# Turning the keys in blocks of 32 by 32 on VectorE and placing them by transfers within SBUF, in a layer on eight cores

## The chip, the cores and the metric

The kernel runs on the eight cores of one Trainium2 chip, and each core computes the same program on its own part of the data. A core has TensorE (PE in the profile), VectorE (DVE), ScalarE (ACT), GpSimd (POOL) and SyncE (SP), which only issues transfers here. The metric is the device time in microseconds of the slowest core, taken as the median of several runs.

## The reference

One layer of a streaming encoder: an HGRN2 mixer (a linear recurrence with a matrix state of 128 by 128 for each of 8 heads), then a SwiGLU channel mixer, each behind an RMS norm. What matters here is how the state ahead of a core's tokens comes about:

```
h = _rmsnorm(x, norm_mix[layer])
q, f, i, g = jnp.split(h @ w_in, [nk, 2 * nk, 2 * nk + HG_HEADS * HG_DV], axis=-1)
fg = lb + (1.0 - lb) * jax.nn.sigmoid(f.astype(F32))
k = 1.0 - fg
logf = jnp.log(fg)
...
new_state = jnp.swapaxes(jnp.exp(g_last), 2, 3) * state + jnp.einsum(
    'bhsd,bhsv->bhdv', k * jnp.exp(g_last - G), v)
```

The prompt has 2048 tokens and the running stream 64 more; D is 1024 and all data is float32. Products of matrices are made of three matmuls each, from a high and a low part of both operands (`three`).

## The kernel before, in words

A core owns 264 tokens (TB). For the tokens ahead of them it doesn't pass a state along: it computes the decayed keys of up to 1784 earlier tokens again, laid out in seven blocks of 256 (14 tiles of 128, padded with zeros), and multiplies them with the normed frames of those tokens ("key sums", M).

**The gates.** `forget` makes f for 128 features of a group of tokens at a time; such a product is called gate J here, and there are 40: eight blocks of features for each of five groups. The first three groups (J 0 to 23) are one block of 256 columns wide, the last two (J 24 to 39) two blocks, 512 columns. A gate is 24 matmuls on TensorE into one of five banks (F_BANK). Behind it run, for each gate: `normed` on VectorE (times the norm's factor), `sigmoid` on ScalarE, `decay` on VectorE (an add-and-multiply, then one scan of 256 columns or two), and `decayed_keys` on GpSimd (differences of the scan, into k_dec). "Slot J" is the pass J of the loop over the gates on an engine; in slot J VectorE does `normed(J)` and `decay(J - 1)`.

**Turning.** The keys are made with the features along the partitions, but the key sums want tokens there. `turn_keys` (L505) turns each tile of 128 by 128 on TensorE into a bank of T_BANK, 112 in all, some gates later by the table of `turned_after`; the last three gates are turned among the first units (LATE_TURNS). `keep_keys_turned` on ScalarE (L964) moves each of them out of the bank into `kraw`, times the token's norm factor rstd_col. That factor comes from `square_frames`, `column_ln` and `column_exp` on ScalarE. `lay_factors` lays it on a diagonal (diag, L926), and `spread_factors` on TensorE (L475) spreads it over a row for `normed`; it stands behind the gates of SPREAD_AFTER, and TensorE waits there for diag.

**The wide groups' data.** For groups 3 and 4, `x_wide_high` (ScalarE, L900) and `x_wide_low` (VectorE, L1275) part eight tiles of x into a high and a low half. There is one buffer of each, so they follow the previous group's last gate tile by tile (in slots 22 and 30).

**The key sums.** Behind the gates come 49 units, seven products of seven token tiles (a Strassen-like scheme: sums and differences of quarters, `combine_keys`, `combine_frames`), each 12 matmuls of 512 columns. `keys_high`, `keys_low`, `frames_high` and `frames_low` make the halves of their operands; `keep_sums` and `add_sums` take the results out of the banks. Then the core's own tokens, the recurrence and the channel mixer follow, which the change leaves as they are.

**Queues.** The order on each engine is written out by hand by the tables (SQUARE_IN, FACTORS_IN, LAY_IN, COMBINE_KEYS_IN and so on). SyncE issues all loads; GpSimd issues eight copies of carried data at gate 7.

Of the kernel before, what the change touches and what calls it, by code (L numbers as in the profile page):

```python
# [21 lines left out]
P = 128  # L22
# [39 lines left out]
T_BANK = (4, 7)  # L62
# [34 lines left out]
def turned_after(J):  # L97

    return {KT * SINGLES - 1: 19, KT * SINGLES: 21, KT * SINGLES + 1: 22, KT * SINGLES + 2: 23}.get(J, J - 5 if J < KT * SINGLES else J - 3)


def kept_after(J):

    return J if J < 3 or J >= 23 else J + 2 if J < 20 else min(J + 1, 22)


LATE_TURNS = {0: GATES - 3, 2: GATES - 2, 4: GATES - 1}
# [8 lines left out]
FIRST_COMBINED_IN = {GATES - 6: 0, GATES - 5: 1, GATES - 4: 2, GATES - 3: 3}  # L116
COMBINE_KEYS_IN = {6: ((1, 0),), 7: ((1, 1),), 11: ((1, 2),), 12: ((1, 3), (2, 0)), 13: ((2, 1), (2, 3)), 14: ((2, 2),),
                   19: ((3, 0),), 20: ((3, 1),), 21: ((3, 2),), 26: ((3, 3),)}
HIGH_PAIR_IN, LOW_PAIR_IN = {2: 0, 4: 1, 5: 2, 6: 3}, {4: 0, 5: 1, 6: 2, 7: 3}
# [57 lines left out]
def hybrid_layer(nc, x_pre, x_own, x_tok, w_all, small, state_in, y_t, state_mid, state_end,  # L177
# [24 lines left out]
    region_k_end = top[0]  # L202
    region_m = top[0]
# [5 lines left out]
    k_dec, region_raw_end = place("k_dec", [P, 4, WIDE])  # L209
# [43 lines left out]
    x_wide_hi = then("x_wide_hi", [P, KT, WIDE], F32R, start=region_m + 4 * (2 * KT * TB // 2 - 4 * WIDE), end=region_m + half_m)  # L253
    x_wide_lo = then("x_wide_lo", [P, KT, WIDE], F32R, start=region_m + half_m + 4 * (2 * KT * TB // 2 - 4 * WIDE), end=region_m_end)
# [87 lines left out]
    t_done, t_kept, kt_hi_ready, kt_lo_ready = sem("t_done"), sem("t_kept"), sem("kt_hi_ready"), sem("kt_lo_ready")  # L342
# [50 lines left out]
    def turned_here(J):  # L393

        return range(max(turned_after(J - 1) + 1, 0), turned_after(J) + 1)
# [56 lines left out]
    with nc.Block() as block:  # L452

        @block.tensor
        def _(pe):
# [43 lines left out]
            def turn_keys(J):  # L499

                pe.wait_ge(k_dec_ready, 2 * J + 2)
                if J >= 2:
                    pe.wait_ge(t_kept, J - 1)
                for i in range(len(tiles_of(J // KT))):
                    mm = pe.transpose(bank[T_BANK[J % 2]][:, tile(i)], k_dec[:, J % 4, tile(i)], ident[:])  # L505
                mm.then_inc(t_done, 1)

            def sums_bank_free(n, d):
# [6 lines left out]
                elif n == 1:  # L515
                    pe.wait_ge(t_kept, GATES)
# [31 lines left out]
            for i in range(WARM):  # L548
                pe.matmul(bank[T_BANK[0]][:, 0:P], ones[:], ones[:], start=True, stop=True)
            for J in range(GATES):  # L550
                g, m = divmod(J, KT)
                forget(g, m)
                if J in SPREAD_AFTER:
                    spread_factors(SPREAD_AFTER.index(J))
                for turned in turned_here(J):
                    if turned == 0:
                        pe.wait_ge(pool_const, 2)
                    turn_keys(turned)
            for u in range(UNITS):
                key_sums(u)  # L560
                if u in LATE_TURNS:
                    turn_keys(LATE_TURNS[u])
# [290 lines left out]
        def _(act):  # L853
# [99 lines left out]
            def keep_keys_turned(J):  # L953

                g, m = divmod(J, KT)
                half, at = m // 4, m % 4 * P
                act.wait_ge(t_done, J + 1)
                if m == 0:
                    act.wait_ge(factor_ready, blocks_of(g)[-1] + 1)
                if J == GATES - KT:  # L960

                    act.wait_ge(x_lo_ready, GATES)
                for i, t in enumerate(tiles_of(g)):
                    op = act_fn(kraw[:, 1 - half, t, at:at + P], bank[T_BANK[J % 2]][:, i * P:(i + 1) * P], ACT.Copy, scale=rstd_col[:, t:t + 1])  # L964
                op.then_inc(t_kept, 1)

            def keys_high(n, p):

                if n == 0:
                    act.wait_ge(t_kept, KT * SINGLES + 4)  # L970
                    act.wait_ge(f_done, GATES - KT + p + 1)
                else:
# [28 lines left out]
            def keep_sums(n, d):  # L1001
# [3 lines left out]
                if n == 2:  # L1005
                    act_fn(to, bank[M_BANK[0][d]][:], ACT.Copy, scale=gmix[:, d:d + 1]).then_inc(m_kept, 1)
                else:
                    act_fn(to, bank[M_BANK[M_SET[n]][d]][:], ACT.Copy).then_inc(m_kept, 1)
# [30 lines left out]
            for J in range(GATES):  # L1039
# [27 lines left out]
            for u in range(UNITS):  # L1067
                n, t = unit(u)
                frames_high(u + AHEAD)
                if u in LATE_TURNS:  # L1070
                    keep_keys_turned(LATE_TURNS[u])
                if pair_in_step(u):
                    keys_high(*pair_in_step(u))
                if OWN_X_AT <= u < OWN_X_AT + KT // 2:
# [168 lines left out]
        def _(dve):  # L1243
# [62 lines left out]

            def keys_low(n, p):
# [15 lines left out]
            def combine_frames(u):  # L1323
# [6 lines left out]
                elif n == 1 and t == 4:  # L1330
                    dve.wait_ge(t_done, GATES)
# [14 lines left out]
            def combine_keys(c, p):  # L1346

                if c == 0:
                    dve.wait_ge(t_kept, KT * (SINGLES + 1))
                    nc.vector.tensor_tensor(raw_keys(0, 1, p), raw_keys(0, 1, p), raw_keys(0, 0, p), ALU.subtract).then_inc(keys_combined, 1)  # L1350
                elif c == 1:
                    dve.wait_ge(kt_lo_ready, PAIRS + p + 1)
                    dve.wait_ge(t_kept, GATES)
# [21 lines left out]
            def add_sums(n, d):  # L1375
# [4 lines left out]
                nc.vector.tensor_tensor(to, bank[M_BANK[M_SET[n]][d]][:], to, ALU.add).then_inc(m_added, 1)  # L1380
# [28 lines left out]
            for J in range(GATES):  # L1409
# [577 lines left out]
```

## Time and profile before

| | |
|---|---|
| median of three runs | 684.94 us (684.9 to 685.62) |
| the profiled execution's own time | 686.05 us |
| span of the slowest core in it (core 2) | 684.3 us |
| spans of the other cores | 679.3 to 683.1 us |
| mean granted clock of the cores | 0.997 to 1.000 |
| TensorE busy | 672.4 us, 98% |
| VectorE busy | 452.8 us, 66% |
| ScalarE busy | 380.7 us, 56% |
| GpSimd busy | 111.1 us, 16% |

The profile is one execution on one core, with times from the start of its span. Its own time is that of the run in which it was taken; the span leaves out what lies before the first and behind the last instruction. The shares hold for the whole span: the gates and the first units, which the change touches, lie in the first 200 us.

### The profile page before, as it was taken

How to read it: one execution, taken by the hardware profiler on the slowest of the kernel's cores; microseconds unless marked ns; L12 is line 12 of the kernel's file. 1: busy time of each engine (PE TensorE's matmuls, PEld its weight loads, DVE VectorE, ACT ScalarE, POOL GpSimd, SP SyncE). 2: the span in 40 equal slices, each digit the busy share in tenths (PEclk: the TensorE clock that was granted, in tenths of full speed). 3: DMA queues.
4: the chain of work that ended last, by engine and by line, in shares of the span. 5: the costliest groups of instructions: out<-in, count | busy, mean ns of one | idle time of the engine just before them, and what ended most of it. 6: DMA issues, size and time to landing. Idle time of an engine off the chain costs nothing.

```text
span 684.3 us, 11890 instructions; the slowest of 8 cores (679.3 to 684.3 us)
## 1 busy us (share of the span) xinstructions
PE 672.4 (98%) x4716; PEld 627.6 (92%) x4716; DVE 452.8 (66%) x680; ACT 380.7 (56%) x653; POOL 111.1 (16%) x185
## 2 busy tenths in 40 slices
PE   7899989999999999999999999999999999999998
PEld 7899978888888888888999999999999999999998
DVE  3577844485888786779678787529757666665442
ACT  5879774663466555448596532477675444444331
POOL 1034422222440000004000000000312222221000
PEclk9999999999999999999999999999999999999999
DMA  8829555000027333584443225316557555555660
GB/s 222 271 85 225 125 176 163 1 1 0 16 78 207 101 108 95 152 270 157 130 154 124 93 93 186 128 58 231 172 165 229 190 178 178 181 171 169 188 203 32
DMA packets 34951, 97.62 MB, mean 143 GB/s; under 512 B 3808, under 2 KB 8928, under 8 KB 34336
## 3 DMA queue, kind: packets, MB, share of 16 engines
q1 hardware_dynamic: 34320, 94.76, 44.6%
q0 software_dynamic: 576, 2.10, 1.3%
q8 instruction: 37, 0.61, 0.4%
q14 instruction: 18, 0.15, 0.1%
HBM read 94.46 MB, written 3.18 MB: 143 GB/s over the span
## 4 chain that ended last, share of the span: by engine, by line
PE 90%; DVE 3%; ACT 2%; DMA 2%; issue 1%; POOL 1%; SPq 1%; DVEq 0%; ACTq 0%
PE bank L457 26%; PE bank L459 26%; PE bank L458 26%; PE bank L623 4%; DMA xt<-x_tok 2%; PE bank L608 2%; PE bank L505 2%; PE bank L723 1%; PE bank L763 1%; DVE cum L1300 1%; PE bank L746 1%; DVE wf_lo L1247 1%; SPq L1810 1%; PE bank L732 1%; DVE x_pre_lo L1268 1%
## 5 line engine op out<-in xcount | busy, mean ns | idle before, releaser
L870 ACT ACTIVATE w_hi<-w_raw 128x1024 fp32r<-128x1024 f32 (+1 forms) x108 | 112.0, 1042 | 135.2 <-PE bank L459 105.4
L1253 DVE TENSOR_TENSOR w_lo<-w_raw,w_hi 128x1024 fp32r<-128x1024 f32 (+1 forms) x108 | 129.7, 1204 | 77.9 <-ACT w_hi L870 77.5
L457 PE MATMUL bank<-h_hi,w_hi 128*128 128x264 f32 x352 | 100.2, 285 | 0.5 <-DVE h_lo L1674 0.5
L458 PE MATMUL bank<-h_lo,w_hi 128*128 128x264 f32 x352 | 99.8, 283 | 0.0
L459 PE MATMUL bank<-h_hi,w_lo 128*128 128x264 f32 x352 | 99.7, 283 | 0.0
L457 PEld LDWEIGHTS bank<-h_hi,w_hi 128*128 128x128 f32 x352 | 66.3, 188 | 0.7 <-DVE h_lo L1674 0.7
L458 PEld LDWEIGHTS bank<-h_lo,w_hi 128*128 128x128 f32 x352 | 66.3, 188 | 0.0
L459 PEld LDWEIGHTS bank<-h_hi,w_lo 128*128 128x128 f32 x352 | 66.0, 188 | 0.0
L457 PE MATMUL bank<-x_pre_hi,wf_hi 128*128 128x256 f32 x192 | 56.8, 296 | 4.3 <-DVE x_pre_lo L1268 2.3
L457 PE MATMUL bank<-x_hi,w_hi 128*128 128x264 f32 x192 | 55.1, 287 | 0.0
L458 PE MATMUL bank<-x_lo,w_hi 128*128 128x264 f32 x192 | 54.4, 283 | 0.0
L459 PE MATMUL bank<-x_hi,w_lo 128*128 128x264 f32 x192 | 54.4, 283 | 0.0
L458 PE MATMUL bank<-x_pre_lo,wf_hi 128*128 128x256 f32 x192 | 54.3, 283 | 0.0
L459 PE MATMUL bank<-x_pre_hi,wf_lo 128*128 128x256 f32 x192 | 54.3, 283 | 0.0
L457 PE MATMUL bank<-x_wide_hi,wf_hi 128*128 128x512 f32 x128 | 51.4, 401 | 0.0
L951 ACT ACTIVATE fn<-fn 128x256 f32<-128x256 f32 (+1 forms) x40 | 20.1, 503 | 54.8 <-DVE fn L1289 54.8
L1289 DVE TENSOR_TENSOR fn<-bank,rstd_pre 128x256 f32<-128x256 f32 (+1 forms) x40 | 21.2, 530 | 44.4 <-PE bank L459 33.5
L457 PE MATMUL bank<-a_hi,w_hi 128*128 128x264 f32 x176 | 50.1, 285 | 0.0
L459 PE MATMUL bank<-x_wide_hi,wf_lo 128*128 128x512 f32 x128 | 50.1, 391 | 0.0
L459 PE MATMUL bank<-a_hi,w_lo 128*128 128x264 f32 x176 | 50.0, 284 | 0.0
L458 PE MATMUL bank<-x_wide_lo,wf_hi 128*128 128x512 f32 x128 | 49.9, 390 | 0.0
L458 PE MATMUL bank<-a_lo,w_hi 128*128 128x264 f32 x176 | 49.7, 282 | 0.0
(226 smaller groups left out, 1796.0 us busy)
## 6 DMA issues: line engine op xcount, KB each, us to landing
w_raw<-w_all SPq DMA_DIRECT2D x100, 512.0 KB, 4.0
xk_raw<-x_tok SPq DMA_DIRECT2D x63, 256.0 KB, 3.6
xt<-x_tok SPq DMA_DIRECT2D x14, 512.0 KB, 8.7
w_stage<-w_all SPq DMA_DIRECT2D x8, 512.0 KB, 9.5
x_wide_raw<-x_pre SPq DMA_DIRECT2D x8, 512.0 KB, 7.6
w_raw<-w_all SPq DMA_DIRECT2D x8, 384.0 KB, 3.9
x_raw<-x_pre SPq DMA_DIRECT2D x2, 1024.0 KB, 8.0
x_own_raw<-x_own SPq DMA_DIRECT2D x1, 1056.0 KB, 8.5
```

Of the source, the lines that this page charges most:

```text
L457: pe.matmul(out, sta_hi, mov_hi, start=start, stop=False, skip_group_check=loose)
L458: pe.matmul(out, sta_hi, mov_lo, start=False, stop=False, skip_group_check=loose)
L459: return pe.matmul(out, sta_lo, mov_hi, start=False, stop=stop, skip_group_check=loose)
L505: mm = pe.transpose(bank[T_BANK[J % 2]][:, tile(i)], k_dec[:, J % 4, tile(i)], ident[:])
L608: mm = pe.matmul(bank[(J + 1) % OWN_BANKS][:, S_AT:S_AT + P], m_sum[:, dt, tile(m)], w_raw[:, (P_I + m) % RING, tile(dt)], start=False, st ...
L623: mm = pe.matmul(bank[G_BANK[m % 2]][:, 0:TB], lo if part == 2 else hi, x_lo[:, i] if part == 1 else x_hi[:, i], start=i == 0 and part == ...
L723: mm = pe.matmul(bank[U_BANK[c][half]][:, tile(s)], kh_tok[p0:p0 + n, g, tile(h)], v_tok[p0:p0 + n, g, tile(h)], start=True, stop=True)
L732: pe.matmul(unit_sums(u), ones[:], by_unit(osq, u), start=True, stop=True).then_inc(onorm_done, 1)
L870: act_fn(w_hi[:, i % RING, 0:cols], w_raw[:, i % RING, 0:cols], ACT.Copy).then_inc(w_hi_ready, 1)
L951: act_fn(to, to, ACT.Sigmoid).then_inc(sig_ready, 1)
L1253: nc.vector.tensor_tensor(w_lo[:, i % RING, 0:cols], w_raw[:, i % RING, 0:cols], w_hi[:, i % RING, 0:cols].bitcast(F32), ALU.subtract).the ...
L1289: nc.vector.tensor_tensor(fn[:, J % 2, 0:w], bank[F_BANK[J % len(F_BANK)]][:, 0:w], rows, ALU.mult).then_inc(fn_ready, 1)
```

## The change

No key is turned on TensorE any more. VectorE's new `turn_keys(J)` turns k_dec in blocks of 32 by 32 into `turned`, two slots after the gate. For each half of a group's eight gates (a "batch", ten of them) sixteen transfers within SBUF, each from 32 partitions to 32 others and 32 KB (256 wide) or 64 KB (512 wide), put the blocks in their place in `kraw`: eight are issued by SyncE (L1916 of the changed kernel) and eight by ScalarE (L979), by the table MOVE_IN. `scale_keys` on ScalarE (L964) then multiplies `kraw` by rstd_col in place, a tile of 512 columns at a time, 28 in all, by SCALE_IN and SCALE_IN_UNIT. The features lie in another order within a half, so the sums are taken out of the banks in that order (`in_bank_order`, `bank_sums`).

`turned` holds two batches for the first three groups and one for the wide ones, so the turn of a batch's first gate waits until an earlier batch has landed: for batches 2 to 5 the one but last, for batches 6 to 9 the last (for batch 6 both). k_dec has two buffers in place of four, with one of its own for the last gate. Around the last gates VectorE's order changes, GpSimd's carried copies move to gate 26, and SyncE's loads stand between the batches.

```diff
+def batch(B):
+    g, half = divmod(B, 2)
+    return tiles_of(g), half, KT * g + 4 * half + 3
+def turned_place(B):
+    return 8 * (B % 2) if B < 2 * SINGLES else 0
+SCALE_IN = {7: ((0, 0),), 8: ((0, 1),), 11: ((1, 0),), 12: ((1, 1),), 15: ((2, 0),), 16: ((2, 1),), 19: ((3, 0),), 20: ((3, 1),),
+            24: ((4, 0), (4, 1)), 27: ((5, 0), (5, 1)), 31: ((6, 0), (6, 1)), 32: ((6, 2), (6, 3)), 35: ((7, 0), (7, 1)), 36: ((7, 2), (7, 3)),
+            39: ((8, 0), (8, 1))}
+MOVE_IN = {6: 0, 10: 1, 14: 2, 18: 3, 22: 4, 26: 5, 30: 6, 34: 7, 38: 8}
+SCALE_IN_UNIT = {0: ((8, 2), (8, 3)), 5: ((9, 0), (9, 1), (9, 2), (9, 3))}
...
-                for turned in turned_here(J):
-                    if turned == 0:
-                        pe.wait_ge(pool_const, 2)
-                    turn_keys(turned)
...
+            def scale_keys(B, i):
+                tiles, half, _ = batch(B)
+                if i == 0:
+                    act.wait_ge(keys_moved[B % 2], moved_count(B))
+                    act.wait_ge(factor_ready, blocks_of(B // 2)[-1] + 1)
+                to = kraw[:, 1 - half, tiles[i]]
+                op = act_fn(to, to, ACT.Copy, scale=rstd_col[:, tiles[i]:tiles[i] + 1])
...
+            def move_keys(B):
+                tiles, half, last = batch(B)
+                q = turned_place(B)
+                act.wait_ge(keys_turned, last + 1)
...
+                for j in range(2, 4):
+                    for i in range(4):
+                        src = turned[32 * i:32 * i + 32, q + j:q + 4 * len(tiles):4].rearrange("p t m a -> p t (m a)")
+                        to = kraw[32 * j:32 * j + 32, 1 - half, tiles.start:tiles.stop, P * i:P * i + P]
+                        act.dma_start(to, src).then_inc(keys_moved[B % 2], 16)
...
-                for upto in range(kept_after(J - 1) + 1, kept_after(J) + 1):
-                    for turned in turned_here(upto):
-                        keep_keys_turned(turned)
                 for i in x_behind_slot(J):
                     x_wide_high(g + 1 - SINGLES, i)
+                for B, i in SCALE_IN.get(J, ()):
+                    scale_keys(B, i)
+                if J in MOVE_IN:
+                    move_keys(MOVE_IN[J])
...
+            def turn_keys(J):
+                B, first = J // 4, J % 4 == 0
+                q = turned_place(B)
+                dve.wait_ge(k_dec_ready, 2 * J + 2)
+                if first and B == 2 * SINGLES:
+                    dve.wait_ge(keys_moved[0], moved_count(B - 2))
+                    dve.wait_ge(keys_moved[1], moved_count(B - 1))
+                elif first and B > 2 * SINGLES:
+                    dve.wait_ge(keys_moved[(B - 1) % 2], moved_count(B - 1))
+                elif first and B >= 2:
+                    dve.wait_ge(keys_moved[B % 2], moved_count(B - 2))
+                blocks = decayed(J).rearrange("p (q b) -> p q b", b=32)
+                nc.vector.transpose(turned[:, q:q + gate_width(J) // 32, J % 4], blocks).then_inc(keys_turned, 1)
...
-                if J >= 1:
+                if 1 <= J < GATES - 1:
                     decay(J - 1)
+                if J >= 2:
+                    turn_keys(J - 2)
                 for i in x_behind_slot(J):
                     x_wide_low(g + 1 - SINGLES, i)
...
-                if g == GATE_GROUPS - 1 and m >= KT - AHEAD:
-                    frames_low(m - (KT - AHEAD))
+                if J == GATES - 2:
+                    frames_low(1)
+                    decay(J)
+                elif J == GATES - 3:
+                    frames_low(0)
+            turn_keys(GATES - 2)
+            dve.wait_ge(keys_turned, GATES - 1)
+            frames_low(2)
             decay(GATES - 1)
...
-                if J == KT - 1:
+                if J == KT * SINGLES + 2:
...
+            move_keys(0)
+            load_x_wide(0, 1)
+            load_frames_whole(6)
+            load_frames_whole(7)
+            move_keys(1)
```

Three places show how the order moves. The first is ScalarE's queue around gate 6. Before, the eviction of turned keys stands behind the diag (`kraw<-bank`; fn is the gate's buffer, rstd_col the tokens' factors):

```order
L917 ACT_TABLE_LOAD
L917 ACTIVATE rstd_col<-rstd_col 128x2 [waits col_ln]
L926 ACTIVATE diag<-ident,rstd_col 128x128 [waits norm_done,factor_ready]
L926 ACTIVATE diag<-ident,rstd_col 128x128
L964 ACTIVATE kraw<-bank,rstd_col 128x128 [waits t_done]
L964 ACTIVATE kraw<-bank,rstd_col 128x128
L951 ACT_TABLE_LOAD
L951 ACTIVATE fn<-fn 128x256 [waits fn_ready]
```

Now the same place holds the eight issues of batch 0, and the first scale waits for the batch behind the next sigmoid:

```order
L921 ACT_TABLE_LOAD
L921 ACTIVATE rstd_col<-rstd_col 128x2 [waits col_ln]
L930 ACTIVATE diag<-ident,rstd_col 128x128 [waits norm_done,factor_ready]
L930 ACTIVATE diag<-ident,rstd_col 128x128
L979 DMA kraw<-turned 32x2x128 [waits keys_turned]
L979 DMA kraw<-turned 32x2x128 x7
L955 ACT_TABLE_LOAD
L955 ACTIVATE fn<-fn 128x256 [waits fn_ready]
L964 ACTIVATE kraw<-kraw,rstd_col 128x512 [waits factor_ready,keys_moved_even]
```

The eight issues now stand between the diag and the sigmoid; two evictions are gone, and one scale has come.

The second place is ScalarE's queue in slot 30, where the last group's x is parted, in the changed kernel (before, an eviction of four tiles stood ahead of the first of these rows, and the next sigmoid behind the last x_wide_hi):

```order
L904 ACTIVATE x_wide_hi<-x_wide_raw_88,consts 128x512 [waits x_freed,x_wide_loaded_second] x4
L904 ACTIVATE x_wide_hi<-x_wide_raw_87,consts 128x512 [waits x_freed,x_wide_loaded_first] x3
L904 ACTIVATE x_wide_hi<-x_wide_raw_87,consts 128x512 [waits f_done,x_wide_loaded_first]
L979 DMA kraw<-turned 32x4x128 [waits keys_turned]
L979 DMA kraw<-turned 32x4x128 x7
L955 ACTIVATE fn<-fn 128x512 [waits fn_ready]
L964 ACTIVATE kraw<-kraw,rstd_col 128x512 [waits factor_ready,keys_moved_even]
```

The issues of batch 6 have come in behind the last x_wide_hi, which waits for the end of gate 31 (f_done).

The third place is VectorE's queue in the same slot, in the changed kernel; the row of the turn is new, and before, x_wide_lo followed the scans directly:

```order
L1319 SCALAR_TENSOR_TENSOR cum<-fn,carry,zeros 128x256 [waits carry_ready,f_ready]
L1321 SCALAR_TENSOR_TENSOR cum<-fn,cum,zeros 128x256 [waits scanned_half]
L1337 STREAM_TRANSPOSE turned<-k_dec 128x16x32 [waits keys_moved_even,k_dec_ready]
L1292 SCALAR_TENSOR_TENSOR x_wide_lo<-x_wide_raw_88,consts,x_wide_hi 128x512 [waits x_hi_ready] x4
L1292 SCALAR_TENSOR_TENSOR x_wide_lo<-x_wide_raw_87,consts,x_wide_hi 128x512 [waits x_hi_ready] x4
L1306 TENSOR_TENSOR fn<-bank,rstd_pre 128x512 [waits scan_ready,f_done]
```

The turn, which waits for the landing of batch 6 (keys_moved_even), now stands ahead of the eight x_wide_lo of gate 32.

## Rows read from the trace of the kernel before

**Rows 1.** the page's chain of waits, by engine

```profile
PE 90%; DVE 3%; ACT 2%; DMA 2%; issue 1%; POOL 1%; SPq 1%; DVEq 0%; ACTq 0%
```

**Rows 2.** groups of instructions, 0 to 330 us: busy us, mean ns | idle before

```profile
L505 PE MATMUL bank<-ident,k_dec 128*128 128x128 f32 x112 | 18.8, 276 | 1.2 <-POOL k_dec L1751 1.2
```

**Rows 3.** chain of waits, gate 31 and first units: start us, us, what

```profile
144.54 0.44 PE bank L505 x4
...
191.92 0.44 PE bank L505 x4
195.14 0.44 PE bank L505 x4
```

**Rows 4.** busy us of PE, PEld, DVE, ACT, POOL; granted clock; DMA share; GB/s

```profile
45.30:91.00 45.70, 43.18 (x360) 42.29 (x358) 32.68 (x60) 39.40 (x90) 20.57 (x58) 1.00 0.74 181
92.20:96.50 4.30, 4.30 (x30) 4.30 (x29) 2.28 (x4) 3.72 (x10) 0.88 (x3) 0.72 0.48 194
138.81:144.73 5.92, 5.92 (x31) 4.89 (x29) 5.54 (x9) 5.79 (x12) 1.77 (x3) 1.00 0.00 0
```

**Rows 5.** groups of instructions of ACT, 45.30 to 91.00 us

```profile
L964 ACT ACTIVATE kraw<-bank,rstd_col 128x128 f32<-128x128 f32 x28 | 8.6, 358 | 3.1 <-PE bank L505 3.1
L951 ACT ACTIVATE fn<-fn 128x256 f32<-128x256 f32 x15 | 6.3, 417 | 3.5 <-DVE fn L1289 3.4
```

**Rows 6.** timeline of ACT, gate 6 and after

```profile
48.90 0.69 ACT L926 ACTIVATE diag<-ident,rstd_col 128x128 f32<-128x128 f32 x2
49.50 0.60 ACT L964 ACTIVATE kraw<-bank,rstd_col 128x128 f32<-128x128 f32 x2
50.12 1.28 ACT L951 ACT_TABLE_LOAD   x1
...
54.29 1.05 ACT L905 ACTIVATE xt<-xt 128x1024 f32<-128x1024 f32 x1
```

**Rows 7.** timeline of DMA issues of SP: start us, us, count

```profile
111.44 2.82 SPq L1857 DMA_DIRECT2D xk_raw<-x_tok  x6
```

**Rows 8.** DMA issues of the first 210 us: count, KB each, median us to landing

```profile
xt<-x_tok SPq DMA_DIRECT2D x14, 512.0 KB, 8.7
...
consts<-small SPq DMA_DIRECT2D x1, 17.0 KB, 2.2
```

**Rows 9.** timeline of PE at 91 us, and the chain of waits behind it

```profile
91.01 1.10 PE L475 MATMUL bank<-diag,ones 128*128 128x256 f32 x2 [2.10 <-ACT diag L926]
...
92.54 0.21 PE bank L457
95.04 0.12 PE bank L458
```

**Rows 10.** timelines of ACT and DVE in gate 30: start us, us, instruction

```profile
140.48 5.01 ACT L900 ACTIVATE x_wide_hi<-x_wide_raw,consts 128x512 fp32r<-128x512 f32 x8
...
138.83 0.54 DVE L1295 TENSOR_SCALAR fn<-fn,oml,lb 128x512 f32<-128x512 f32 x1
...
140.19 0.75 DVE L1304 TENSOR_TENSOR_SCAN cum<-fn,cum,zeros 128x256 f32<-128x256 f32 x1
141.25 6.13 DVE L1275 SCALAR_TENSOR_TENSOR x_wide_lo<-x_wide_raw,consts,x_wide_hi 128x512 fp32r<-128x512 f32 x8 [0.31 <-ACT x_wide_hi L900]
```

**Rows 11.** groups of instructions, first 330 us, of ACT

```profile
L999 ACT ACTIVATE xk_hi<-xk_raw 128x512 fp32r<-128x512 f32 x21 | 13.2, 634 | 13.9 <-PE bank L459 13.9
```

**Rows 12.** timeline of DVE, two slots of group 0

```profile
39.62 0.42 DVE L1289 TENSOR_TENSOR fn<-bank,rstd_pre 128x256 f32<-128x256 f32 x1
...
42.24 0.42 DVE L1289 TENSOR_TENSOR fn<-bank,rstd_pre 128x256 f32<-128x256 f32 x1
```

**Rows 13.** timelines of ACT and DVE around gate 38 and the first units

```profile
186.77 0.64 ACT L951 ACTIVATE fn<-fn 128x512 f32<-128x512 f32 x1 [2.81 <-DVE fn L1289]
...
188.68 1.20 DVE L1313 TENSOR_TENSOR kt_lo_even<-kraw,kt_hi_even 128x1024 fp32r<-128x1024 f32 x1
189.80 0.69 DVE L1321 TENSOR_TENSOR xk_lo<-xk_raw,xk_hi 128x512 fp32r<-128x512 f32 x1
```

More of the change, by code:

```diff
@@ L61 @@
 NORM_BANK, OWN_NORM_BANK = 3, 7
-T_BANK = (4, 7)
+WARM_BANK = 4
 M_BANK = ((3, 5, 6, 1), (4, 7, 0, 2))
@@ L202, in hybrid_layer @@
     region_k_end = top[0]
+    k_dec, _ = place("k_dec", [P, 2, WIDE], offset=region_k_end - 2 * 4 * WIDE)
     region_m = top[0]
@@ L208, in hybrid_layer @@
     cum, _ = place("cum", [P, 2, WIDE])
-    k_dec, region_raw_end = place("k_dec", [P, 4, WIDE])
+    turned, region_raw_end = place("turned", [P, 4 * 4, 4, 32])
     xsq, _ = place("xsq", [P, 2, TB])
@@ L391, in keys_combined_count, with moved_count, decayed, in_bank_order @@
         return combined_order.index((c, p)) + 1
-    def turned_here(J):
-        return range(max(turned_after(J - 1) + 1, 0), turned_after(J) + 1)
+    def moved_count(B):
+        return 16 * 16 * (B // 2 + 1)
+    def decayed(J):
+        return k_dec[:, J % 2, 0:gate_width(J)] if J < GATES - 1 else k_dec_last[:, 0:gate_width(J)]
+    def in_bank_order(t):
+        return t.rearrange("p (m i a) -> p i m a", i=4, m=4)
+    def bank_sums(n, d):
+        return bank[M_BANK[M_SET[n]][d]][:].rearrange("p (i m a) -> p i m a", i=4, m=4)
     def raw_keys(s, j, p):
@@ L497, in forget @@
                 mm.then_inc(f_done, 1)
[L499 to L506, printed above, removed]
             def sums_bank_free(n, d):
@@ L548, in _ @@
             for i in range(WARM):
-                pe.matmul(bank[T_BANK[0]][:, 0:P], ones[:], ones[:], start=True, stop=True)
+                pe.matmul(bank[WARM_BANK][:, 0:P], ones[:], ones[:], start=True, stop=True)
             for J in range(GATES):
@@ L1857, in load_frames, with move_keys @@
                     sp.dma_start(xk_raw[:, r % XR], x_tok[HALF_T * s + unit(u)[1]][:, half * HALF:(half + 1) * HALF]).then_inc(xk_loaded[r % XR], 16)
+            def move_keys(B):
+                tiles, half, last = batch(B)
+                q = turned_place(B)
+                sp.wait_ge(keys_turned, last + 1)
+                if B == 2 * (GATE_GROUPS - 1):
+                    sp.wait_ge(x_lo_ready, GATES)
+                for j in range(2):
+                    for i in range(4):
+                        src = turned[32 * i:32 * i + 32, q + j:q + 4 * len(tiles):4].rearrange("p t m a -> p t (m a)")
+                        to = kraw[32 * j:32 * j + 32, 1 - half, tiles.start:tiles.stop, P * i:P * i + P]
+                        sp.dma_start(to, src).then_inc(keys_moved[B % 2], 16)
             sp.dma_start(consts[:], small).then_inc(consts_loaded, 16)
@@ L1870, in _ @@
                     load_frames_whole(TILES * b + i)
[L1871 to L1878 removed]
+            move_keys(0)
[3 more added lines that the diff above has]
+            move_keys(1)
+            load_x_wide(0, 0)
+            move_keys(2)
+            load_frames_whole(8)
+            load_frames_whole(9)
+            move_keys(3)
+            load_x_wide(1, 1)
+            load_frames_whole(10)
+            load_frames_whole(11)
+            move_keys(4)
+            load_x_wide(1, 0)
+            load_frames_whole(12)
+            load_frames_whole(13)
+            move_keys(5)
+            sp.wait_ge(wf_lo_ready, KT)
+            for u in range(XR):
+                load_frames(u)
+            for B in (6, 7, 8):
+                move_keys(B)
+            for u in range(XR, UNITS):
+                if u == XR + 3:
+                    move_keys(9)
                 load_frames(u)
```

70 lines of the change are left out of this document (30 added, 40 removed).

## The prediction

> **What bounds the kernel now.** The page's chain of waits comes first: 90% of it is TensorE [rows 1]. So what leaves TensorE is a gain, unless another engine takes its place, and a wait of TensorE is a loss. The groups of instructions give what the change takes away: 112 turns [rows 2]. Their mean of 276 ns is pipelined time; in the chain four back to back take 0.44 us, 0.11 each [rows 3].
>
> Next the busy times by stretch [rows 4]. In the one before 91.00 us, gates 6 to 22, TensorE is busy for 43.18 of 45.70 us, ScalarE for 39.40: it has 6.30 to spare, of which 3.1 are waits for turned keys and 3.5 for VectorE [rows 5]. In gate 31 (138.81 to 144.73) the three run level, TensorE 5.92, VectorE 5.54, ScalarE 5.79. The stretch of the gates is nearly balanced, and what is added to ScalarE shows soon.
>
> TensorE's timeline shows that once already: it stands 2.10 us at 91.01, released by ScalarE's diag, and behind that the granted clock is 0.72 for the stretch; a matmul of gate 23 takes 0.21 us there and 0.12 once the clock is back [rows 4, 9]. The 0.72 over 4.30 us gives 1.2 us lost in that window alone; with the spread and the turn ahead of it, 1.10 and 0.43 us long at half speed, it is about 1.7.
>
> **The change part by part.**
>
> *Turns off TensorE.* From gate 24 on, 16 groups of four: 16 x 0.44 = 7.0 [rows 3]. Four more pairs (gates 20 to 23) are turned behind gate 23: 4 x 0.22 = 0.9. Together **-7.9**. The other 20 pairs (4.4 us) lie ahead of gate 23, where I expect ScalarE to set the end, so they are not counted but as in A. The 112 evictions with a scale leave ScalarE too.
>
> *A: ScalarE up to the diag that TensorE waits for behind gate 22.* ScalarE issues eight transfers in each of slots 6, 10, 14 and 18, 32 ahead of that diag. No row shows an issue by ScalarE. SyncE's take 2.82 us for six, 0.47 each, at 256 KB [rows 7]; that is the nearest row, and I take 0.46. The other end is nothing, if issuing runs wholly beside the engine's work. My terms, from ScalarE's own side:
> - 14 pairs of evictions go. A pair lengthens its timeline by 0.50 (the diag's 0.60 and the next table load are 0.62 apart with overlap) [rows 6]: -7.0. Their waits go as well: -3.1 [rows 5].
> - 7 scales of 512 in their place at 0.6 (the 128x512 copy takes 0.634, with some overlap) [rows 11]: +4.2. The ends are 0.5 and 0.63.
> - 32 issues: +14.7. An issue starts while the instruction ahead is still running, so the first of each batch is covered by a diag (0.69, twice), a sigmoid (0.42) or a squaring (1.05 and some 0.15 of its read-out): -3.0 [rows 5, 6].
> - A scale waits until its batch has landed. The smallest load shown, 17 KB, takes 2.2 us, the 512 KB one 8.7 [rows 8]; a transfer here is 32 KB, so I take 2.2. Behind batch 0 stand a table load and a sigmoid (1.7), behind batch 2 two short ones (0.8), the others are covered: 0.5 + 1.4 = +1.9.
> - VectorE sets the pace in group 0: 2.62 us from one gate's first instruction to the next, without a gap [rows 12]. Four turns precede batch 0. Price of a 128x256 turn: no row; half of a 128x512 add-and-multiply (0.54) below, a scan (0.75) above [rows 10]; I take 0.36, nearer to the plain pass, as no element waits for another: +1.4.
> - SyncE issues its half of a batch, and the loads of frames stand behind it, so a squaring waits: +1.2, an estimate between 0 and 3.7 (eight issues).
> - The pair of turns that TensorE did at half clock behind the stall goes: -0.4 [rows 9].
>
> Sum **A = +9.9**: gate 23 starts at about 102 us in place of 92.2. TensorE also waits some microseconds behind gate 14 for block 2's diag; that lies inside A, as ScalarE is behind anyway.
>
> *B: gate 32.* From batch 6 on there is one buffer of turned keys, so VectorE's turn(28) in slot 30 waits for all 16 transfers of batch 6. ScalarE issues its half only behind eight copies x_wide_hi, the last of which waits for the end of gate 31 (144.5) [rows 3, 10]. Behind turn(28) on VectorE stand the eight x_wide_lo, which gate 32 needs at once; before, the first was done at 142.0, ahead of need. Now: seven issues to the start of the last, 3.2; landing 2.2; the turn 0.69 (between 0.54 and 1.5, two scans); the first x_wide_lo 0.77 (6.13 for eight) [rows 10]. That is 6.9, less the 0.2 that the turn on TensorE filled: 6.7. The low clock behind such a stall adds 1.7 as at 91 us; while it holds, TensorE is slower than VectorE's 0.77 a tile, so that pace costs nothing more. **B = +8.4**.
>
> The same kind of wait stands in slots 26 and 34 (turns 24 and 32), 5.9 us each, for VectorE alone. I cost it at nothing: no x_wide_lo stands behind it, and five banks let TensorE run gates ahead. If that cover were gone, each would cost what is over the gate's spare time, about 2.
>
> *C: slot 38 and the first units.* ScalarE's issues of batch 8 start with sigmoid 38, at 186.8; the last lands 3.2 + 2.2 later, at 192.2. VectorE's turn(36) waits for it, and behind that stand kt_lo (1.2), xk_lo of unit 1 (0.69), decay 38 (0.54 + 1.5), normed 39 and two turns (2.1), xk_lo of unit 2 (0.69): ready at 199.6 [rows 10, 13]. A unit takes 2.78 (3.22 between the turns less 0.44 [rows 3]), so unit 2 wants it at 191.9 + 0.2 + 2 x 2.78 = 197.6. TensorE waits 2.0, and with up to 1.7 for the clock I take **C = +3.5** (0 to 6).
>
> *At nothing:* the scales from slot 24 on and the sums read in another order of 32 columns (the same size; ScalarE and VectorE wait for TensorE there); the carried copies that GpSimd issues at gate 26 in place of gate 7 (a wide gate leaves GpSimd most of its time); two buffers of k_dec in place of four, whose turn follows one slot later.
>
> Sum: -7.9 + 9.9 + 8.4 + 3.5 = **+13.9** on the profiled execution's own 686.05 (span 684.3 of its slowest core): 699.95. The median of the runs shown, 684.94, lies 1.11 lower, so the forecast against it is **698.8 us**.
>
> **A rule against the trace.** Rows first: a turn of 128 by 128 costs TensorE 0.11 us in the chain, so all 112 are worth 12.3 us [rows 2, 3]. The Trainium skill, "VectorE: DVE Perf Modes", sections "The three transpose paths" and "Rules for kernel authors", gives 390 ns for a TensorE turn and 311 ns for VectorE's, notes that the latter only turns blocks of 32 by 32, and advises TensorE where the result may lie in PSUM. That speaks against this change; by its 390 ns 43.7 us would leave TensorE, which the 0.11 here does not bear out.
>
> **The rivals.**
> 1. *Issuing is cheap on ScalarE.* At some 0.08 us an issue: A is -7.0 - 3.1 + 4.2 + 2.6 + 1.9 + 1.4 + 1.2 - 0.4 = +0.8; B is 0.6 + 2.2 + 0.69 + 0.77 - 0.2 + 1.7 = 5.7; C is 0. With -7.9 that is -1.4: 683.5, the other side of no change. It decides below some 0.12 us an issue. For it: no row of ScalarE's queue. Against: six SyncE issues in a row at 0.47 each [rows 7]. In the Trainium skill, "DMA: Bandwidth & Descriptors", section "Issuing engines are not separate DMA queues", the time to initiate a transfer is "usually small relative to the DMA itself"; here 0.47 stands against 2.2 [rows 7, 8].
> 2. *All hidden.* Nothing is late, and the 112 turns bring 12.3: 672.6. Against it is ScalarE's 6.30 us to spare.
> 3. *The two queues wait for each other.* SyncE and ScalarE issue the same batch at once; if one generator serves both, an issue on ScalarE takes up to 0.92. Then A grows by 14.7, B by nothing (SyncE's half is out early), C by little: 713.5. For it: only that 0.47 hardly depends on the size. The Trainium skill, "Perfetto Trace Analysis", section "DMA Instruction — HWDGE (DVE, Sync)", has a generator that is locked while it makes descriptors; no row of before shows two queues at it.
> 4. *The change doesn't do what it says*: the order shows all turns gone from TensorE and 80 issues on ScalarE, so a mere 0.01.
>
> **How the numbers follow.** Forecast 0.66, with its own range 691 to 707 (landings of 2 to 4 us, issues of 0.35 to 0.5, turns of 0.54 to 1.5 a wide gate). Rival 1 0.14, rival 2 0.05, rival 3 0.08, anything else 0.07. From 682 to 709 lie 0.62 of the forecast, 0.10 of rival 1 and some 0.07 of the rest. A measurement of this kernel tells about 0.2% (1.4 us) from no change. Faster: half of rival 1 (its 683.5 is at the bound), rival 2 and a little more, 0.15. Same: 0.05. Slower: 0.80.
>
> **What would show it.** In the changed profile: issues on ScalarE's queue of 0.4 to 0.5 us, eight in a row; TensorE waiting for diag some 4 us behind gate 14 and about 10 behind gate 22; 6 to 7 us for x_wide_lo at gate 32, with VectorE standing for the transfers ahead of turn(28); a short wait for xk_lo in the first units; no L505 group; the stretch from the own tokens on as long as before. Issues far under 0.2 us, or gate 23 starting before 95 us, would make the forecast wrong; so would a gate 32 that waits under 3 us.

## The result, and the profile after

The changed kernel takes 721.62 us (median of four runs, 718.07 to 727.75), the kernel before 684.92 in the same series: 1.0544 times as long, 95% interval 1.0468 to 1.0619. That is 36.7 us slower, where 13.9 were forecast, and lies outside the range that was given. The direction was right, and most of the places; three of the sizes and one cover were not.

The chain of waits on the page of after answers to [rows 1]; the page is that of core 6, the slowest:

```profile
PE 73%; DVE 6%; DMA 6%; ACT 6%; ACTq 4%; issue 3%; SPq 2%; POOL 0%; DVEq 0%
```

TensorE's share falls from 90% to 73%, and what takes its place are the transfers, ScalarE and ScalarE's queue of issues. In this execution cores 6 and 7 were granted a lower clock than the other six through much of the wide gates (6.30 us a gate where the others take 5.44), so everything below is read on core 0, whose span of 716.6 us is close to that of the other five, and the ratios further down leave out runs that such a clock on some cores made clearly longer.

A table by stages shows where the time went. It is worked out from TensorE's timeline of core 0: a stage runs from the start of a gate's or unit's first matmul to the next one's (us, counted from the span's first instruction).

| core 0 | start of gate 23 | gates 23 to 28 | 29, 30 | 31, 32 | 33 to 39 | units 0 to 6 | 7 to 12 | rest | span |
|---|---|---|---|---|---|---|---|---|---|
| before | 90.97 | 32.84 | 12.70 | 11.86 | 41.46 | 20.61 | 16.32 | 455.1 | 681.8 |
| after | 108.85 | 32.51 | 19.02 | 21.18 | 38.08 | 25.11 | 16.82 | 455.0 | 716.6 |
| difference | +17.9 | -0.3 | +6.3 | +9.3 | -3.4 | +4.5 | +0.5 | 0 | +34.8 |

The gain is there: a wide gate without a wait takes 5.44 us in place of 5.92. Everything from unit 13 on is as before. All the loss lies in four places, and what TensorE waited for on core 0 from 40 to 245 us names them (waited for, us in total, times, longest):

```profile
PE bank L495 <- ACT diag L930: 16.7, 3, 10.4
PE bank L477 <- DVE x_wide_lo L1292: 8.3, 1, 8.3
PE bank L477 <- DVE fn L1306: 5.7, 1, 5.7
PE bank L477 <- DVE x_pre_lo L1285: 3.9, 2, 2.3
PE bank L477 <- DVE xk_lo L1353: 3.7, 2, 2.5
```

The first row is L926's wait of before [rows 9], 2.1 us once there, and 10.44 here behind gate 22, 4.39 behind gate 29 and 1.92 behind gate 14. The second is gate 32, the last the first units; the third and fourth are what the narrow gates lost on the way.

**The narrow gates.** ScalarE's timeline on core 0 around batch 0 answers to [rows 6]; ACTq rows are its issues:

```profile
47.36 0.73 ACTq L979 DMA_DIRECT2D kraw<-turned  x1
47.67 0.39 ACT L930 ACTIVATE diag<-ident,rstd_col 128x128 f32<-128x128 f32 x1
48.13 5.75 ACTq L979 DMA_DIRECT2D kraw<-turned  x7
53.91 1.28 ACT L955 ACT_TABLE_LOAD   x1 [5.86 <-issue]
55.21 0.42 ACT L955 ACTIVATE fn<-fn 128x256 f32<-128x256 f32 x1
58.66 0.72 ACT L964 ACTIVATE kraw<-kraw,rstd_col 128x512 f32<-128x512 f32 x1 [3.04 <-DMA kraw<-turned]
```

The reader is to see two losses in a row: ScalarE stands 5.86 us while its queue issues, does two things, and stands 3.04 more for the batch that it has just issued. Over the narrow gates from gate 6 to gate 23, ScalarE of core 0 waited for (us in total, times, longest):

```profile
ACT L955 <- issue: 11.2, 2, 5.9
ACT fn L955 <- DVE fn L1306: 8.9, 8, 2.7
ACT rstd_pre L936 <- issue: 4.8, 1, 4.8
ACT kraw L964 <- DMA kraw<-turned: 4.4, 2, 3.0
ACT fn L955 <- issue: 4.0, 1, 4.0
ACT xt L909 <- DMA xt<-x_tok: 0.5, 1, 0.5
```

Its own issues held it for 20.0 us (the three rows with issue), and the batches on their way for 4.4. All 80 issues by line (ns min, median, max), ScalarE's and then SyncE's, with the times to landing:

```profile
L979 ACTq DMA_DIRECT2D kraw<-turned x80: 592/622/1623, 47.4 to 239.8; - x80
DMA to landing us min/median/max: 1.9/2.4/6.2
...
L1916 SPq DMA_DIRECT2D kraw<-turned x80: 585/601/1987, 43.5 to 241.9; - x80
DMA to landing us min/median/max: 1.8/2.5/8.9
```

An issue within SBUF takes 0.60 to 0.62 us in the median, 0.65 from one to the next, on either queue; the loads had shown 0.47 [rows 7]. The landing, counted from the start of the issue, is 2.4 and 2.5 in the median, a little over the 2.2 that was taken, but it ran to 6.2 and 8.9.

**The wide gates.** VectorE on core 0 in slots 26 and 30:

```profile
132.65 0.75 DVE L1321 TENSOR_TENSOR_SCAN cum<-fn,cum,zeros 128x256 f32<-128x256 f32 x1
141.09 0.71 DVE L1337 STREAM_TRANSPOSE turned<-k_dec 128x512 f32<-128x512 f32 x1 [7.70 <-DMA kraw<-turned]
...
162.30 0.75 DVE L1321 TENSOR_TENSOR_SCAN cum<-fn,cum,zeros 128x256 f32<-128x256 f32 x1
172.99 0.71 DVE L1337 STREAM_TRANSPOSE turned<-k_dec 128x512 f32<-128x512 f32 x1 [9.94 <-DMA kraw<-turned]
173.62 5.35 DVE L1292 SCALAR_TENSOR_TENSOR x_wide_lo<-x_wide_raw,consts,x_wide_hi 128x512 fp32r<-128x512 f32 x8
```

Slot 30 is as forecast: the turn waits for the transfers, and x_wide_lo for the turn [rows 10]. Slot 26 has the same wait, which the prediction priced at nothing. ScalarE and TensorE behind it:

```profile
143.54 0.64 ACT L955 ACTIVATE fn<-fn 128x512 f32<-128x512 f32 x1 [10.47 <-DVE fn L1306]
150.60 0.69 ACT L930 ACTIVATE diag<-ident,rstd_col 128x128 f32<-128x128 f32 x2
...
151.34 1.22 PE L495 MATMUL bank<-diag,ones 128*128 128x256 f32 x2 [4.39 <-ACT diag L930]
174.48 0.77 PE L477 MATMUL bank<-x_wide_hi,wf_hi 128*128 128x512 f32 x1 [8.27 <-DVE x_wide_lo L1292]
```

VectorE's wait makes normed 27 late, that sigmoid 27 on ScalarE, and behind it in ScalarE's order stand the factors and the diag that TensorE spreads behind gate 29.

The busy times by stretch on core 0 (columns as in [rows 4]; the first stretch runs from ScalarE's slot 6 to the end of the stall behind gate 22, the others are gates 29 and 30, 31 and 32, and 33 to 39):

```profile
45.30:108.59 63.29, 42.92 (x319) 42.00 (x319) 32.79 (x73) 35.35 (x68) 15.69 (x47) 0.87 0.51 134
141.10:160.12 19.02, 14.63 (x52) 11.49 (x51) 12.47 (x17) 9.80 (x16) 8.83 (x17) 0.82 0.51 87
160.12:181.29 21.17, 12.90 (x50) 10.22 (x49) 10.88 (x17) 7.66 (x12) 1.31 (x3) 0.84 0.11 26
181.29:219.38 38.09, 38.09 (x169) 31.54 (x168) 28.61 (x40) 12.30 (x20) 13.47 (x24) 1.00 0.22 51
```

In the stretches that grew, ScalarE and VectorE have time to spare: ScalarE is busy for 35.35 of 63.29 us in the first. What grew is waits. The granted clock is 0.82 to 0.87 in each that holds a long stall and 1.00 in the one that has none.

### The profile page after: what moved, and what is told of

It is laid out like the page before. It is cut to its first block, busy times and chain, and to the rows that moved or that the text cites. A ratio compares the mean times of both kernels' runs of the same rounds, so it can differ in the third digit from the quotient of the medians.

```text
span 726.0 us, 11757 instructions; the slowest of 8 cores (713.1 to 726.0 us)
## 1 busy us (share of the span) xinstructions
PE 683.7 (94%) x4604; PEld 636.0 (88%) x4604; DVE 465.2 (64%) x720; ACT 370.0 (51%) x569; POOL 106.6 (15%) x185
## 4 chain that ended last, share of the span: by engine, by line
PE 73%; DVE 6%; DMA 6%; ACT 6%; ACTq 4%; issue 3%; SPq 2%; POOL 0%; DVEq 0%
PE bank L477 21%; PE bank L478 21%; PE bank L479 21%; ACTq L979 4%; PE bank L627 4%; DMA kraw<-turned 3%; DMA xt<-x_tok 2%; PE bank L612 2%; DVE fn L1306 1%; ACT xt L909 1%; ACT x_wide_hi L904 1%; SPq L1916 1%; PE bank L727 1%; PE bank L767 1%; DVE cum L1317 1%
## 5 line engine op out<-in xcount | busy, mean ns | idle before, releaser
L477 PE MATMUL bank<-x_pre_hi,wf_hi 128*128 128x256 f32 x192 | 60.2, 313 | 8.4 <-DVE fn L1306 4.2
L477 PE MATMUL bank<-x_wide_hi,wf_hi 128*128 128x512 f32 x128 | 56.3, 440 | 8.3 <-DVE x_wide_lo L1292 8.3
L479 PE MATMUL bank<-x_pre_hi,wf_lo 128*128 128x256 f32 x192 | 58.2, 303 | 0.0
L478 PE MATMUL bank<-x_pre_lo,wf_hi 128*128 128x256 f32 x192 | 58.2, 303 | 0.0
L478 PE MATMUL bank<-x_wide_lo,wf_hi 128*128 128x512 f32 x128 | 55.4, 433 | 0.0
L479 PE MATMUL bank<-x_wide_hi,wf_lo 128*128 128x512 f32 x128 | 55.2, 431 | 0.0
L477 PE MATMUL bank<-kt_hi_even,xk_hi 128*128 128x512 f32 x112 | 44.7, 399 | 6.2 <-DVE xk_lo L1353 6.2
L477 PEld LDWEIGHTS bank<-x_pre_hi,wf_hi 128*128 128x128 f32 x192 | 41.4, 216 | 9.8 <-DVE fn L1306 4.4
```

What stands on the lines that cost most here:

```text
L477: pe.matmul(out, sta_hi, mov_hi, start=start, stop=False, skip_group_check=loose)
L478: pe.matmul(out, sta_hi, mov_lo, start=False, stop=False, skip_group_check=loose)
L479: return pe.matmul(out, sta_lo, mov_hi, start=False, stop=stop, skip_group_check=loose)
```

## The experiments

Ratios are to the kernel before on the same chip, with their 95% intervals; stages are those of core 0, as in the table above.

**The turn behind x_wide_lo.**

```diff
-                if J >= 2:
-                    turn_keys(J - 2)
                 for i in x_behind_slot(J):
                     x_wide_low(g + 1 - SINGLES, i)
+                if J >= 2:
+                    turn_keys(J - 2)
```

> VectorE's turn of a slot is put behind the x_wide_lo of that slot (slots 22 and 30), nothing else changes. Theory, that gate 32 waits only because turn(28), blocked by the transfers of batch 6, stands ahead of x_wide_lo on VectorE: the two gates 31 and 32 take about 12 us in place of 21, the time falls by 8 to 10 us to about 712. Rival, that the transfers themselves are late and whoever waits for them holds TensorE up next: the wait moves to the gates after 32, and the time falls by under 4 us.

Gates 31 and 32 took 11.12 us in place of 21.18, somewhat less than the theory gave; the ratio was 1.0442 (1.0372 to 1.0511). VectorE still stood for the transfers, 7.6 us in the longest case, and gate 32 no longer noticed. The units 0 to 12 took 48.7 us in place of 41.9 on core 0, in the median of the eight cores 43.5 in place of 42.5, so some of the gain was given back there. The wait at gate 32 is the order on VectorE, not the transfers as such.

**Factors spread one gate later.**

```diff
-SPREAD_AFTER = (3, 10, 14, 22, 24, 29, 30)
+SPREAD_AFTER = (3, 10, 14, 22, 24, 30, 31)
```

> TensorE spreads the factors of the last two blocks one gate later (behind gates 30 and 31 in place of 29 and 30), nothing else changes. Theory, that the 5 us wait behind gate 29 comes from slot 26, where VectorE stands for the transfers of batches 4 and 5 and makes the sigmoids 27 and 28 and the diag behind them late, while VectorE itself has caught up by gate 30: gates 29 and 30 take about 11.5 us in place of 19, the time falls by 6 to 8 us to about 714.5. Rival, that VectorE's backlog alone holds TensorE through the banks: gates 29 to 31 wait for normed instead, and the time falls by under 2 us.

Gates 29 and 30 took 11.12 us in place of 19.02, ratio 1.0426 (1.036 to 1.0492). VectorE's late start in slot 26 holds TensorE through the diag alone; once the diag is out of the way, the banks cover it, as the prediction said.

**Twelve transfers on SyncE, four on ScalarE.**

```diff
-                for j in range(2, 4):      (ScalarE)
+                for j in range(3, 4):
...
-                for j in range(2):         (SyncE)
+                for j in range(3):
```

> Of the sixteen transfers of a batch SyncE issues twelve and ScalarE four (before, eight and eight); nothing else changes. Theory, that ScalarE's time in the narrow gates goes into issuing, 0.65 us apiece: 16 fewer issues ahead of the diag that TensorE waits for behind gate 22 bring gate 23 forward by 7 to 10 us, and four fewer ahead of turn(28) bring gate 32 forward by 2 to 3 more: about 710. Rival, that the landing of a batch and the scales that wait for it set ScalarE's pace: SyncE's part now takes 7.7 us in place of 5.1, so gate 23 comes no earlier than 3 us, or later than before.

A miss for the theory in the narrow gates: gate 23 started at 105.6 in place of 108.9. Gates 29 and 30 fell to 13.1 and 31 and 32 to 19.4, which fits fewer issues ahead of them; ratio 1.0404 (1.0365 to 1.0443). What ScalarE waited for from gate 6 to gate 23 tells why:

```profile
ACT kraw L964 <- DMA kraw<-turned: 13.7, 3, 5.4
ACT fn L955 <- DVE fn L1306: 8.9, 8, 2.7
ACT L955 <- issue: 4.3, 2, 2.3
ACT rstd_pre L936 <- issue: 2.2, 1, 2.2
ACT fn L955 <- issue: 1.6, 1, 1.6
```

The time in issues fell from 20.0 us to 8.1, and the scales' waits rose from 4.4 to 13.7: SyncE's part now took longer, and the scale stood right behind. So the theory became: ScalarE loses a batch's whole time, issue and landing.

**The same with later scales, and later scales alone.**

```diff
-SCALE_IN = {7: ((0, 0),), 8: ((0, 1),), 11: ((1, 0),), 12: ((1, 1),), 15: ((2, 0),), 16: ((2, 1),), 19: ((3, 0),), 20: ((3, 1),),
-            24: ((4, 0), (4, 1)), 27: ((5, 0), (5, 1)), ...
+SCALE_IN = {9: ((0, 0),), 10: ((0, 1),), 13: ((1, 0),), 14: ((1, 1),), 17: ((2, 0),), 18: ((2, 1),), 23: ((3, 0), (3, 1)),
+            25: ((4, 0), (4, 1)), 29: ((5, 0), (5, 1)), ...
```

> As the run with twelve transfers on SyncE and four on ScalarE, and the scales of batches 0 to 5 stand one to four slots later, so that ScalarE no longer waits for a batch that is still on its way. Theory, formed after that run, that ScalarE loses a batch's whole time, issue and landing, because its own scale stands right behind the issue (13.7 us of such waits took the place of the issues that went): gate 23 starts at 93 to 98 us in place of 105.6, the time is 702 to 706. Rival, that something else paces the narrow gates (VectorE with its turns, or the loads of frames that SyncE issues behind its transfers): gate 23 stays above 102 us.

> The scales of batches 0 to 5 stand later, as in the run with twelve and four transfers, but ScalarE issues eight of each batch as in the change; nothing else differs from the change. It fills the fourth field of the two by two. Theory, that ScalarE loses issue and landing in a row, and that what is taken from one goes to the other as long as the scale stands right behind: without the split only the waits go (3 to 6 us in the change), gate 23 starts at 101 to 105 us, against 107.7 for the change, 105.6 for the split alone and 93.4 for both. Rival, that the waits of the scales were all of it and the issues are covered: gate 23 at 93 to 96 us.

Start of gate 23, median of the eight cores:

| | scales right behind | scales later |
|---|---|---|
| 8 and 8 | 107.7 | 102.7 |
| 12 and 4 | 105.6 | 93.4 |

Before, it is 90.8. Either move alone gives 2 to 5 us, both together 14.3: with the wait gone, sixteen issues fewer are worth 9.3 us, 0.58 each. The ratios were 1.0288 (1.0234 to 1.0343) with both and 1.0434 (1.0415 to 1.0453) with the later scales alone. The rivals, that VectorE's turns, SyncE's loads or the waits alone pace the narrow gates, fall.

**The narrow gates turned on TensorE again.** The 24 narrow gates are turned and evicted as before the change, into the new order of columns; only batches 6 to 9 are transferred.

```diff
+                for turned_now in turned_here(J):
...
+                    turn_keys(turned_now)
...
+                    to = kraw[:, 1 - half, t].rearrange("p (i m a) -> p m i a", i=4, m=4)[:, m % 4]
+                    src = bank[T_BANK[J % 2]][:, i * P:(i + 1) * P].rearrange("p (i a) -> p i a", i=4)
+                    op = act_fn(to, src, ACT.Copy, scale=rstd_col[:, t:t + 1])
...
-MOVE_IN = {6: 0, 10: 1, 14: 2, 18: 3, 22: 4, 26: 5, 30: 6, 34: 7, 38: 8}
+MOVE_IN = {30: 6, 34: 7, 38: 8}
```

> The change is undone for the 24 narrow gates (turned on TensorE and taken out by ScalarE as before the change, into the new order of columns) and kept for the 16 wide ones; only batches 6 to 9 are transferred. Theory, that the loss of the narrow gates is ScalarE's issuing and that the wait behind gate 29 comes from batches 4 and 5: gate 23 starts at 92 to 94 us in place of 108, gates 29 and 30 take 11 to 12 us in place of 19, and what stays is gate 32 (about 9 us) and the first units (about 5), less 7 for the turns of the wide gates: 692 to 697. Rival, that VectorE's turns and the transfers slow the wide gates by themselves: gates 29 and 30 still take 17 us or more, and the time is 700 or over.

Gate 23 started at 88.3, some 4 us earlier than expected and 2.7 ahead of before; gates 29 and 30 took 11.77, gates 31 and 32 still 22.20, the first units 26.5; ratio 1.0171 (1.0132 to 1.021). The loss of the narrow gates and that behind gate 29 are those of batches 0 to 5. Turns of wide gates that wait for nothing cost TensorE nothing: gates 33 to 39 took 38.08, as in the change. Why gate 23 came even ahead of before was not followed up.

**ScalarE's issues a slot earlier.**

```diff
-MOVE_IN = {6: 0, 10: 1, 14: 2, 18: 3, 22: 4, 26: 5, 30: 6, 34: 7, 38: 8}
+MOVE_IN = {6: 0, 10: 1, 14: 2, 18: 3, 22: 4, 25: 5, 29: 6, 33: 7, 37: 8}
```

> ScalarE issues its half of batches 5 to 8 one slot earlier, in the slot in which VectorE turns the batch's last gate (25, 29, 33, 37 in place of 26, 30, 34, 38); nothing else changes. Theory, that VectorE stands so long in slots 26, 30 and 38 because ScalarE's half is queued behind the next gate's sigmoid and, in slot 30, behind eight x_wide_hi: turn(28) no longer waits and gates 31 and 32 take 11 to 13 us in place of 22, gates 29 and 30 13 to 15 in place of 19, the first units 1 to 3 less: 702 to 708. Rival, that the transfers take their time wherever they are issued: VectorE's waits shrink by less than half, and the time falls by under 6 us.

Gates 29 and 30 took 11.80, gates 31 and 32 11.23, with VectorE's order left as it was; the first units stayed at 25.25, a miss. One run alone can be compared, at 701.41 us, just under the range, so there is no interval. In slot 29 of the change the data was ready, and ScalarE stood idle for 7.24 us; in slot 30 the same issues stood behind a sigmoid and eight x_wide_hi.

**All moves together, and the hybrid.** In both, ScalarE issues a slot earlier, the turn stands behind x_wide_lo, and slot 38's turn behind the unit's operands; one keeps the narrow gates on TensorE, the other has the whole change with 12 and 4 transfers and later scales.

```diff
+                if J >= 2 and J != GATES - 2:
+                    turn_keys(J - 2)
...
                 if J == GATES - 2:
                     frames_low(1)
                     decay(J)
+                    turn_keys(J - 2)
```

> As the run in which the narrow gates are turned on TensorE, and in the wide gates ScalarE issues a slot earlier, the turn stands behind x_wide_lo, and in slot 38 behind the unit's operands and decay 38. Theory, that of the wide gates nothing but the waits behind blocked queues costs time: gates 31 and 32 take 11.1 us in place of 22, the first seven units 21 to 23 in place of 25.7, and with the 16 turns of four gone from TensorE the kernel is faster than before the change: 679 to 683 where before is 685. Rival, that the transfers of the wide gates cost by themselves: no better than 686.

> The whole change with all these moves: twelve and four transfers, scales later, ScalarE's issues of batches 5 to 8 a slot earlier, the turn behind x_wide_lo and, in slot 38, behind decay 38. Theory, that the loss is a sum of waits in the order of the queues: gate 23 at 93 to 98 us, gates 29 to 32 together 22 to 25 in place of 41, the first units 22 to 24: 683 to 690. Rival, that turning on VectorE and transfers cost by themselves: 695 or more.

The hybrid came out level with before, 1.0011 (0.9996 to 1.0027), the whole change at 1.0063 (1.0037 to 1.0088), some 4 us more. The gates did what was expected (gate 23 at 89.2 and 93.4, gates 31 and 32 at 11.12 in both), the first units did not: 28.05 and 25.65. VectorE's longest waits in the hybrid from 170 to 215 us:

```profile
DVE xk_lo L1395 <- ACT xk_hi L1057: 7.8, 4, 5.5
DVE x_sum L1412 <- DMA xk_raw<-x_tok: 1.9, 2, 1.4
```

ScalarE's issues of batch 8, now in slot 37, stood ahead of the units' first xk_hi: a repair in one queue had become a wait in the next.

**Batch 8 issued last in slot 37.**

```diff
-                if J in MOVE_IN:
+                if J in MOVE_IN and J != 37:
                     move_keys(MOVE_IN[J])
...
                 for b in ROWS_IN.get(J, ()):
                     keep_factors(b)
+                if J == 37:
+                    move_keys(8)
```

> As the reordered run with the narrow gates turned on TensorE, and ScalarE issues its half of batch 8 behind the keys and frames of the first units in slot 37 (ahead of them before). Theory, formed after that run, that its first units took 27 us in place of 20.6 because these issues delayed xk_hi of unit 0 by 5 us on ScalarE, and with it normed 38, sigmoid 39 and xk_lo of units 1 to 3 on VectorE: the first seven units take 20 to 24 us, the time is 679 to 683 where before is 685. Rival, that the first units wait for the chain of turn(36) to turn(39) and the two buffers of k_dec whatever ScalarE does: 26 us or more, no faster than before.

> As the whole change with all its moves in order, and ScalarE's half of batch 8 issued last in slot 37. Theory, that with the order of the queues mended the whole change is left with what the narrow gates cost ScalarE (gate 23 at 94 us in place of 91, gates 29 and 30 at 12.9 in place of 11.1) less the turns: first units 20 to 24 us in place of 25.7, 682 to 687. Rival, that the units keep 25 us and more: 687 to 692.

> The same kernel as the run with the narrow gates on TensorE and batch 8 issued last in slot 37, once more, to see whether the gain of 0.36% against the kernel before holds: 681 to 683 where before is 684 to 686. Rival, that it was chance: within 0.15% of before.

The hybrid's first units took 22.3 us, and it is a little faster than the kernel before, by some 0.4%: 0.9964 (0.9949 to 0.9978), and 0.9964 (0.9952 to 0.9976) when it was run again. The whole change took 20.4 for the first units, as the theory gave, but the time missed it at 1.0061 (1.0039 to 1.0083), since units 7 to 12 went from 18.1 to 21.7. VectorE's wait there, in the whole change:

```profile
DVE x_sum L1372 <- DMA xk_raw<-x_tok: 6.8, 1, 6.8
```

These are loads that SyncE issues behind its twelve transfers of batch 9 (8.59 us of issues). The twelve alone don't explain it: with eight transfers VectorE stood for such a load for 4.1 us in the hybrid, and for 7.2 on core 0 of the run with the factors spread later, where units 7 to 12 took 23.2. The cause stays open.

## Why the prediction was wrong, by its own steps

- **Turns off TensorE, -7.9: right.** A wide gate takes 5.44 in place of 5.92, 0.48 less where 0.44 was taken. The 390 ns that the prediction held against the 0.11 is given in the Trainium skill, "VectorE: DVE Perf Modes", section "The three transpose paths", for bf16; the data here is float32.
- **A, +9.9: mis-sized; about 17 to 18.** Two terms failed. The issues stood at 14.7 less 3.0 of cover, 11.7; ScalarE stood 20.0 for them: +8.3. Their price was taken from loads (0.47), while issues within SBUF follow each other at 0.65, and the first two batches, with single issues of up to 1.6, took 6.5 and 6.0 us where the other two took 5.1. The scales' waits were 4.4 on core 0 in place of 1.9: +2.5, as batch 0 landed 5.4 to 6.2 us after its issues began; why it took so long is not shown. On the other side VectorE, put at +1.4, held ScalarE no longer than before (2.7 us from 45.30 on, where core 0 had 2.8), and a load held a squaring for 0.5 in place of 1.2. Together that is 8.6, where 8.0 were missing. The two by two shows that issue and wait stand in a row.
- **B, gate 32, +8.4: right in mechanism, small in size.** Gates 31 and 32 cost 9.3 more, with two turns of 0.44 less in them: +10.2. Seven issues to the start of the last took 4.5 in place of 3.2, which is 1.3 of the 1.8; the turn took 0.71 as taken. The wait was 8.27 where 6.7 was forecast, which leaves 1.9, close to the 1.7 that was taken for the lower clock behind it.
- **Slot 26, costed at nothing: the step that failed outright.** The prediction named VectorE's wait and a cover, five banks; but behind VectorE's normed stands ScalarE's sigmoid, and behind that the diag of the next blocks, which no bank covers. It cost 6.3, or 7.2 with the two turns that left, where the prediction had given about 2 if the cover were gone: 4.39 of waiting, and the lower clock behind it (0.82 over the two gates). Moving the spread by one gate took all of it away. Had the diag been followed back as far for slot 26 as it was for gate 22, it would have been seen.
- **C, +3.5: right in place, small in size.** 4.5, or 5.8 with three turns that left. Batch 8's last transfer landed 7.2 us after sigmoid 38 began, where 5.4 was taken, 1.3 of the difference from seven issues at 0.65 to the start of the last. TensorE then waited 2.52 for xk_lo of unit 1, which had been given no wait, and 1.20 for unit 2: 3.7 in place of 2.0. The other 0.6 is not settled.
- **At nothing: right** for the sums (598 ns an eviction in either order) and for slot 34, where VectorE stood 4.72 us and TensorE didn't notice. Gates 23 to 28 gained 0.3 in place of 1.8, as gate 23 ran at a low clock behind its 10 us stall.

By core 0 the steps miss 8.0 + 7.2 + 1.8 + 2.3 + 1.5 + 0.5 (units 7 to 12) = 21.3, against 34.8 - 13.9 = 20.9 between span and forecast. The median lies 1.9 us higher still, as the slowest core sets the time, and the spans of the cores in the other three runs differ by 5.6 to 8.8 us, where it was 5.0.

Of the rivals, cheap issues and a full gain fell. Two queues that wait for each other had been given 713.5, near the result for a wrong reason. SyncE and ScalarE issued batch 2 side by side, and ScalarE batch 6 alone:

```profile
81.76 5.11 SPq L1916 DMA_DIRECT2D kraw<-turned  x8
...
82.08 5.13 ACTq L979 DMA_DIRECT2D kraw<-turned  x8
...
166.33 5.16 ACTq L979 DMA_DIRECT2D kraw<-turned  x8
```

Eight take 5.1 us in each case, so neither queue was slowed in its issuing by the other there. The landings were longer with both, 3.2 us in the median of ScalarE's batch 2 and 2.0 of batch 6; SyncE had issued loads shortly before batch 2, so this is not shown to be the second queue. The Trainium skill, "Perfetto Trace Analysis", section "DMA Instruction — HWDGE (DVE, Sync)", has one generator locked while it makes descriptors; if so, by estimate from these times its part of an issue is at most half of it here.

## What to carry to other kernels

Take the price of an issue from an issue of the same kind: count it on the issuing engine in full, and add the landing if that engine uses the data next. Put issues into the slot in which the data is ready and the engine idle: one slot earlier took gates 29 to 32 from 40.2 us to 23.0. Where an engine sets the pace, take issues off it and put what uses the data some slots later; one without the other gave 2 to 5 us here, both 14. When a wait is called hidden, follow it over every engine to the next thing that TensorE waits for, not only to the buffer that seems to cover it.

## What the runs showed of the hardware

Issues of transfers within SBUF mostly took 0.65 us from one to the next at 32 KB and at 64 KB, on ScalarE and SyncE alike, where loads of 256 KB from memory took 0.47 [rows 7]. What stood behind them on ScalarE waited for all of them, 5.86 us in batch 0. The transfers landed in 1.8 us at best, 8.9 at worst. VectorE's turn in blocks took 0.42 us for 128x256 and 0.69 for 128x512, a little more than the add-and-multiply (0.40 and 0.54) and less than the scans (0.75 and 1.5).
